# Filling work between attention steps, dealt out in pieces half as long

### What is the reference?

```python
h = rms(x, g_pre_mix)
z = h @ w_in                                   # 1024 -> 3088 columns
S_new, o_g = gla_scan(S0, qg, kg, vg, gg)      # 4 heads, dk 64, dv 128
o_g = rms(o_g, g_gla_out) * silu(r_g)
# 4 heads, two halves of 64; alibi bias; block-causal mask in chunks of 64
p = softmax(s1 + bias) - lam * softmax(s2 + bias)
o_d = rms(p @ v, g_subln) * (1 - lam_init)     # the sample: 2048 cached keys + 16 new
o = concatenate([o_g, o_d])
x = x + rms(o @ w_out, g_post_mix)
f = rms(x, g_pre_ffn)
x = x + rms(square(relu(f @ w_ff_up)) @ w_ff_down, g_post_ffn)
```

### Which lines change?

The filling work is cut finer. W0, SK1, SK2 and SS, in one piece each before, have two pieces; SP has four instead of two, W1 and W2 eight instead of four. A piece is now one 512-column product (W1, W2), four transposes (W0, SK1, SK2) or two key tiles (SS, SP). The estimated costs per piece are halved to match, with SS and SP set to 0.22 us. FILL (0.32) and GAP_FILL (0.45) stay. Products, operands and banks are the same; a bank is reported full after the last piece. The store WC of a tile goes in after the second W1 piece of the next, the same place in the work as before.

```diff
-SUBS = {"W1": 4, "W2": 4, "SP": 2}
-COST = {"KV": 0.45, "U": 0.45, "F": 0.25, "O": 0.7, "W0": 0.5, "W1": 0.435, "W2": 0.435, "SK1": 0.45, "SK2": 0.45,
-        "SS": 0.5, "SP": 0.45, "SSN": 0.5, "SPN": 0.25, "UP": 1.73, "DN": 6.9}
+SUBS = {"W0": 2, "W1": 8, "W2": 8, "SK1": 2, "SK2": 2, "SS": 2, "SP": 4}
+COST = {"KV": 0.45, "U": 0.45, "F": 0.25, "O": 0.7, "W0": 0.25, "W1": 0.218, "W2": 0.218, "SK1": 0.23, "SK2": 0.23,
+        "SS": 0.22, "SP": 0.22, "SSN": 0.5, "SPN": 0.25, "UP": 1.73, "DN": 6.9}
...
-    k = [e[0:3] for e in w].index(("W1", q, 0)) + 1
+    k = [e[0:3] for e in w].index(("W1", q, 1)) + 1
...
-                if ev[0] == "W0":
+                if ev[0] == "W0" and ev[3]:
                     hold = n + 2
...
-                for kc in range(8):
+                for kc in range(4 * k, 4 * k + 4):
                     ins = pe.transpose(bkb[b][:, kc, 0:nt], ocs(o)[0:nt, kc * 128:(kc + 1) * 128], ident[0:nt, 0:nt])
-                full(ins, b)
+                if last:
+                    full(ins, b)
...
-                for kc in range(2 * k, 2 * k + 2):
-                    ins = pe.matmul(bank[b][0:nt, :], lhsT=oT[:, kc, 0:nt], rhs=Wout[:, kc, n * 512:(n + 1) * 512],
-                                    start=kc == 0, stop=kc == 7, skip_group_check=True)
+                ins = pe.matmul(bank[b][0:nt, :], lhsT=oT[:, k, 0:nt], rhs=Wout[:, k, n * 512:(n + 1) * 512],
+                                start=k == 0, stop=last, skip_group_check=True)
...
-                for kt in range(4):
+                for kt in range(2 * k, 2 * k + 2):
                     for h in range(4):
                         ins = pe.matmul(bank[b][:, (kt * 4 + h) * 32:(kt * 4 + h + 1) * 32], lhsT=kTs[:, kt, h, :],
...
-                pr = k
+                pr = k // 2
...
-                for kt in range(4):
+                for kt in range(2 * (k % 2), 2 * (k % 2) + 2):
```

More of the change, by code:

```diff
@@ L234, in place_residual_loads @@
 def place_residual_loads(tl):
-    order = [e[1] for e in tl if e[0] == "W0"]
+    order = [e[1] for e in tl if e[0] == "W0" and e[3]]
     buf, _ = residual_buffers(order)
@@ L680, in build_program @@
         group_last[s_[0]] = n
-    ord_W0 = [e[1] for e in tl if e[0] == "W0"]
+    ord_W0 = [e[1] for e in tl if e[0] == "W0" and e[3]]
     posW = {o: i for i, o in enumerate(ord_W0)}
@@ L847, in pe_prog @@
                 nt = ntok(o)
-                if o == 0:
+                if k == 0 and o == 0:
                     pe.wait_ge(S["sfs"], 8)
                     pe.wait_ge(S["glz"], 16)
-                else:
+                elif k == 0:
                     pe.wait_ge(S["eoc"], 2 * (place[(o - 1) // 2] + 1))
                     pe.wait_ge(S["gl%d" % slot[o]], 16 * (nth[o] + 1))
-                for kc in range(8):
+                for kc in range(4 * k, 4 * k + 4):
                     ins = pe.transpose(bkb[b][:, kc, 0:nt], ocs(o)[0:nt, kc * 128:(kc + 1) * 128], ident[0:nt, 0:nt])
-                full(ins, b)
+                if last:
+                    full(ins, b)
             elif kind in ("W1", "W2"):
@@ L870, in pe_prog @@
                 m = o
-                if kind == "SK1":
+                if kind == "SK1" and k == 0:
                     pe.wait_ge(S["ks%d" % (m % 2)], 16 * (m // 2 + 1))
                 k0 = 0 if kind == "SK1" else 2
[L874 to L877, removed]
+                for h in range(4):
+                    ins = pe.transpose(bkb[b][:, k * 4 + h, :], ksb[m % 2][:, k0 + k, h * 128:(h + 1) * 128], ident[:, :])
+                if last:
+                    full(ins, b)
             elif kind == "SS":
                 m = o
[L880 to L884, removed]
-                for kt in range(4):
+                if k == 0:
+                    freed(pe, ("SK1", m))
+                    freed(pe, ("SK2", m))
+                    if m == 0:
+                        freed(pe, ("KV", 0))
+                        freed(pe, ("Q2", 0))
+                for kt in range(2 * k, 2 * k + 2):
                     for h in range(4):
```

### What did one profiled run look like?

How to read it: one execution, slowest core, us unless ns; L and a number is a source line. 1 busy time by engine, 2 the same in 40 slices (tenths; PEclk the granted TensorE clock), 3 DMA queues, 4 the chain that set the end, 5 groups by cost and what they waited for, 6 DMA issues and landing times.

```text
span 2124.5 us, 45606 instructions; the slowest of 8 cores (2107.0 to 2124.5 us)
## 1 busy us (share of the span) xinstructions
PE 2006.8 (94%) x16910; PEld 1108.5 (52%) x16910; DVE 1009.0 (47%) x1889; ACT 1178.5 (55%) x2250; POOL 212.0 (10%) x295
## 2 busy tenths in 40 slices
PE   3899999998999999998888899999999999999997
PEld 1566666665566656665454444444444444444444
DVE  2566666665556656566554433334242433332322
ACT  2677777768888888887788332323232323232322
POOL 2222332221011111100101000000000000000000
PEclk9999999999999999999999999999999999999999
DMA  8532333325364565541819725050405041323211
GB/s 295 152 103 100 112 107 108 101 91 98 88 112 92 109 119 101 100 82 61 171 58 187 140 51 124 16 120 7 118 20 119 21 102 38 85 55 85 50 43 41
DMA packets 138740, 200.70 MB, mean 94 GB/s; under 512 B 76896, under 2 KB 97696, under 8 KB 137632
## 3 DMA queue, kind: packets, MB, share of 16 engines
q1 hardware_dynamic: 97680, 162.13, 26.1%
q0 software_dynamic: 40848, 35.66, 12.3%
HBM read 164.39 MB, written 60.49 MB: 106 GB/s over the span
## 4 chain that ended last, share of the span: by engine, by line
PE 85%; DMA 6%; DVE 3%; ACT 2%; issue 2%; SPq 1%; POOL 0%; DVEq 0%; ACTq 0%; POOLq 0%
PE ps L976 21%; PE ps L963 21%; PE ps L772 10%; PE ps L950 10%; PE ps L994 6%; PE ps L763 6%; PE ps L865 5%; DMA s_wst<-win 2%; ACT s_PT L1023 1%; DMA x1s<-s_xre 1%; PE ps L899 1%; PE ps L999 1%; PE ps L744 1%; PE ps L876 1%; DVE s_accS L1481 1%
## 5 line engine op out<-in xcount | busy, mean ns | idle before, releaser
L1023 ACT ACTIVATE s_PT<-ps,s_k_btab 128x1024 bf16<-128x1024 f32 (+1 forms) x544 | 567.8, 1087 | 105.1 <-PE ps L994 85.7
L963 PE MATMUL ps<-s_fT,s_Wup 128*128 128x512 bf16 (+1 forms) x2304 | 456.5, 360 | 10.2 <-DVE s_accS L1481 6.2
L976 PE MATMUL ps<-s_Wdn,s_upT 128*128 128x512 bf16 (+1 forms) x2112 | 457.9, 379 | 0.0
L950 PE MATMUL ps<-s_KV,s_PT 128*128 128x130 bf16 x4224 | 338.2, 223 | 19.2 <-DVE s_accS L1481 18.0
L963 PEld LDWEIGHTS ps<-s_fT,s_Wup 128*128 128x128 bf16 x2304 | 210.0, 99 | 253.9 <-issue 14.1
L976 PEld LDWEIGHTS ps<-s_Wdn,s_upT 128*128 128x128 bf16 (+1 forms) x2112 | 207.5, 98 | 248.7 <-issue 0.7
L1178 ACT ACTIVATE s_rst<-ps 128x512 f32<-128x512 f32 (+1 forms) x288 | 159.2, 556 | 285.6 <-PE ps L963 281.9
L950 PEld LDWEIGHTS ps<-s_KV,s_PT 128*128 128x128 bf16 x4224 | 249.6, 98 | 122.6 <-issue 117.2
L1541 DVE TENSOR_TENSOR s_upT<-s_rst 128x512 bf16<-128x512 f32 (+1 forms) x288 | 183.5, 640 | 251.1 <-ACT s_rst L1178 249.7
L772 PE MATMUL ps<-s_Win,s_hT 128*128 128x512 bf16 (+1 forms) x1056 | 250.5, 386 | 18.3 <-POOL s_Win L1592 15.0
L994 PE MATMUL ps<-s_qT,s_KV 64*128 64x256 bf16 (+1 forms) x2176 | 211.8, 273 | 13.0 <-ACT s_PT L1023 10.3
(11 more groups left out here) (168 smaller groups left out, 1790.4 us busy)
## 6 DMA issues: line engine op xcount, KB each, us to landing
s_xin<-xp SPq DMA_DIRECT2D x32, 512.0 KB, 3.7
s_x1r<-x1s SPq DMA_DIRECT2D x32, 512.0 KB, 6.6
s_xres<-x1s SPq DMA_DIRECT2D x32, 512.0 KB, 6.5
yp<-s_yf SPq DMA_DIRECT2D x32, 512.0 KB, 3.7
s_wst<-win SPq DMA_DIRECT2D x5, 2048.0 KB, 27.8
s_xre<-xp SPq DMA_DIRECT2D x19, 512.0 KB, 3.7
x1s<-s_xre SPq DMA_DIRECT2D x19, 512.0 KB, 3.3
kp<-s_kf SPq DMA_DIRECT2D x32, 256.0 KB, 3.5
```

Source lines behind the costliest of these rows:

```text
L950: ins = pe.matmul(bank[6 + qt][:, s * VW:(s + 1) * VW], lhsT=pt[:, s, q0:q0 + 128], rhs=Vat(h, 2 * m + t), start=m == 0 and t == 0 and s == 0,
L963: ins = pe.matmul(bank[b][:, 0:ntk], lhsT=Wup[:, kc, c_ * 128:(c_ + 1) * 128], rhs=fT[gp % 2][:, kc, 0:ntk], start=kc == 0, stop=kc == 7, ...
L976: ins = pe.matmul(bank[b][0:nt, :], lhsT=upT[:, c_, kk * 128:kk * 128 + nt], rhs=Wdn[c_ // 8][:, c_ % 8, n * 512:(n + 1) * 512], start=c_ ...
L1023: act.activation(out=PT[n % NPT][:, :, 0:w], in_=ps[:, 2 + 2 * sl:4 + 2 * sl, 0:w], func=AF.Exp, bias=C["btab"][:, bi:bi + 1])._wait_ge(S[ ...
```

### How long did it take before?

| | |
|---|---|
| median of 3 runs | 2131.44 us (2125.17 to 2133.6) |
| profiled execution, its own time | 2126.0 us |
| its span, slowest core | 2124.5 us |
| TensorE busy in the span | 2006.8 us, 94% |
| ScalarE busy | 1178.5 us, 55% |
| VectorE busy | 1009.0 us, 47% |
| granted TensorE clock, slowest core | 0.987 of full speed |
| chain that ended last | 85% TensorE; L950 10%, L865 5%, L899 1%, L876 1% |

### What was expected?

TensorE was taken to set the pace in attention. Boundary waits 7 us plus waits for exponentials 3 us, less 2 us for switches, gave 8 us off 2131.4: forecast 2123 us, range 2110 to 2138.

### Faster or slower?

Run time stayed within half a per cent, up by 0.36%.

The change made the kernel a little slower: medians of 21 runs each are 2134.23 us with it and 2129.84 us before, and the ratio is 1.0036, 95% interval [1.0019, 1.0053], some 7.7 us. (The ratio leaves out runs in which one die ran at a lower clock, so it is not the quotient of the two medians.) The profiled execution took 2135.44 us; its cores span 2112.4 to 2133.9 us.

The account below looks back on a forecast made before the run.

Parts of the forecast that it names:

- TensorE sets the pace, and the change removes no work: Attention stretch, 760 to 960 us: TensorE is busy 193.72 of 200 us, ScalarE 176.33; no product and no byte is removed.
- At least three small pieces stand in each boundary between heads: Head boundaries: filling left of 0.552 us takes at least three 0.218 us pieces, removing 7 of 18.0 us of accumulator waits.
- TensorE's waits for exponentials shrink by 3 of 10.3 us: Attention stretch, 760 to 960 us: with no step overfilled by as much, 3 of 10.3 us of these waits go.
- The waits for the transposed tile stay: TensorE's waits for s_oT, 10.0 us, depend on the pause after the last transposes and stay.
- More switches cost 2 to 4 us: Sample's value products: splitting adds two product starts in each of 16 units, 4 us at most, likelier 2.
- The price per split: Sample's value products: four of 258 columns take 0.56 us, 0.11 us more than two 512-column products with as many columns.
- The strongest way to slower: Boundary waits come from VectorE's queue, so no gain; added starts cost 4 us, some single transposed groups are exposed: 2137 us.

### Why was the prediction wrong?

It forecast 2123 us, 8 us less than before. The kernel became 0.36% slower, about 7.7 us; the time itself lies inside the range of 2110 to 2138 us.

**The main cause is that finer pieces bring the next entry of the common order closer behind a product that VectorE has yet to deal with.** Two kinds of entry were caught by it. With both put two steps later the changed kernel ran at 0.9972 [0.9949, 0.9995] of the kernel before, against 1.0036 [1.0019, 1.0053] as it was. Neither move alone gave that.

**The first kind stands on ScalarE.** The planner deals the zero-cost entry behind a finished tile, the post-norm statistics, sooner after the tile's last product: in the same step 5 times in 31 instead of never. ScalarE then stands in front of it until VectorE has been through the bank. In the same step this took 1.73 us on average, one step behind 0.35 us, two or more steps behind nothing. In all ScalarE's waits there grew from at most 3.0 us to at least 9.2 us on every core, and in one traced case ScalarE stood 2.02 us and TensorE after it 1.89 us for the exponential behind. Moving ScalarE's followers (the statistics and the sample's exponential) two steps later, with TensorE's order untouched, brought the ratio from 1.0036 to 0.9999 [0.9978, 1.0020]; the same move in the kernel before gave 0.9994. (The intervals of 1.0036 and 0.9999 just touch.) The Trainium skill, "Perfetto Trace Analysis", section "Sequencer Loop", has the rule: an engine instruction in the queue waits for its semaphores. This trace agrees: the exponential behind had its scores at 1147.13 us and started only at 1149.44 us, after the operation that waited.

**The second kind is a bank opened too soon.** At step 328, a head's first, four small pieces stand ahead of the value products, and the last of them opened the bank whose output projection had just ended. TensorE waited 2.89 us there, and on seven of eight cores the granted clock then fell, on one of them to 0.54 of full speed over 3.5 us. Holding this opening and a like one at step 409 back made steps 320 to 336 3.5 us shorter, but alone it left the kernel at 1.0036, since a wait of 5.0 us for the transposed tile, which the kernel before has as well, came up behind the one at step 409. On top of the later followers it took the kernel from 0.9999 to 0.9972.

Point by point:

- *TensorE sets the pace, and the change removes no work.* This held. It is also why the order of small things on the other engines matters: the exponentials are only two steps ahead.
- *At least three small pieces stand in each boundary between heads, which saves 7 of the 18.0 us that TensorE waits there for the accumulators.* The direction was right, the size was not: the wait fell by 2.4 us, to 15.6. Worked out from the planner's two lists, the premise was wrong. Three or more pieces stand in 41 of the 63 boundaries; 14 have none, and 8 have one or two. The filling in all of them is the same, 37.4 us before and 37.8 us after: where one piece of 0.43 us stood there is more now, where two made 0.87 us there are often three that make 0.65. The largest single waits, over 2 us, stayed. The same feature caused the step-328 wait, which the prediction did not look for.
- *TensorE's waits for exponentials shrink by 3 of 10.3 us, as no step is overfilled as much.* This is the step that failed most, for it has the wrong sign. They grew to 16.4 us. The prediction took filling as something that only TensorE does; it left out that every piece drags entries of VectorE and ScalarE behind it in the same order.
- *The waits for the transposed tile stay.* They fell, 10.0 to 3.9 us between 560 and 1150 us, so not only the pause after the transposes sets them. The prediction kept them out of its sum.
- *More switches cost 2 to 4 us, for the sample's value products alone.* The price per split was right, 0.12 us where 0.11 us was forecast. That the finer cut costs nothing much in itself is shown by the ratio of 0.9972 with both side effects out.
- *The strongest way to slower: the boundary gains nothing and added starts cost 4 us, 2137 us.* The time came close to it, but by another mechanism.

What stays open is how the loss splits between the two kinds, and which is the larger. The intervals are about 0.002 to either side. The spans averaged over the cores, which scatter less, put the changed kernel with later followers 2.6 us above the kernel before, and the kernel before with the same move 1.9 us below, so 4.5 us were still there; holding the openings back on top took 6.2 us, while alone it took nothing that shows. The effects do not add up, and at step 409 both kinds stand together: the projection cut fine alone gave 1.0027, everything but the projection cut fine gave 1.0006 (but 5.2 us more averaged over the cores), and removing one wait can bring up another. How much the sample's exponential takes of the followers' share is also open: with only the statistics moved the ratio was 1.0010 [0.9990, 1.0031]. Nor did the total of TensorE's waits for exponentials follow the time closely: it was 11.2 to 13.9 us in the kernel before with later followers, more than the 7.7 to 11.5 us without, and that kernel was no slower. No run put the early followers alone into the kernel before.

### What carries over to other kernels?

When filling work is dealt out in a common order, cutting it finer also moves what the other in-order engines do behind it: put such followers at a set distance behind their product, and not where the filling happens to stop. Here none of the statistics that stood two or more steps behind their product had to wait. Before packing more pieces into a short gap, check that none of them opens a buffer whose last user has only just finished. And judge a single wait that disappears by the stretch behind it: twice here removing or adding nearly 3 us of waiting was given back within 40 steps.

### What did the runs show that was not expected?

- A wait of 2.89 us of TensorE at a boundary cost more than itself: on one core the granted clock was 0.54 in the 3.5 us behind it. It fell on seven of eight cores and stayed at 1.00 on the eighth, and with that opening held back it stayed at 1.00 there on all eight. ScalarE went without work for 4.37 us.
- Two pieces moved ahead of the value products in the kernel before made 16 steps 4.6 us longer (20.6 to 25.2 us), and 16 other steps 3.1 us longer (27.8 to 30.9 us), but the latter came back at once in the next 32 steps (47.9 to 43.8 us).
- After the change ScalarE waited 1.73 us on average for statistics dealt in the same step as their product, 0.35 us one step behind, and nothing two or more steps behind.
